# Cross attention with scores and values as three products of rounded high and low parts

**Profile.** How to read it: one execution, slowest core, us unless ns; L and a number is a source line. 1 busy time by engine, 2 the same in 40 slices (tenths; PEclk the granted TensorE clock), 3 DMA queues, 4 the chain that set the end, 5 groups by cost and what they waited for, 6 DMA issues and landing times.

```text
span 1251.8 us, 20871 instructions
## 1 busy us (share of the span) xinstructions
PE 1224.1 (98%) x8351; PEld 993.9 (79%) x8351; DVE 662.9 (53%) x809; ACT 555.1 (44%) x756; POOL 553.1 (44%) x270
## 2 busy tenths in 40 slices
PE   8999999889999999999999999999999999999997
PEld 6787777779888877888888888888787777887876
DVE  7877568755657332463152251344678765442832
ACT  5444553444644334532132222235243479885242
POOL 4333227634766312844444444446443332333454
PEclk9999999999999999999999999999999999999998
DMA  7552112111263211323322232223422421122231
GB/s 265 195 167 85 67 53 83 53 37 38 74 215 101 84 49 42 112 85 101 101 88 98 101 101 88 97 101 101 143 86 83 126 68 68 52 68 70 99 100 69
DMA packets 35387, 119.40 MB, mean 95 GB/s; under 512 B 4576, under 2 KB 4832, under 8 KB 34912
## 3 DMA queue, kind: packets, MB, share of 16 engines
q1 hardware_dynamic: 30624, 105.99, 25.1%
q10 hardware_dynamic: 4672, 12.13, 3.0%
HBM read 110.50 MB, written 2.10 MB: 90 GB/s over the span
## 4 chain that ended last, share of the span: by engine, by line
PE 86%; DVE 8%; ACT 3%; issue 2%; DMA 0%; POOL 0%; ACTq 0%; DVEq 0%
PE banks L1540 21%; PE banks L1541 21%; PE banks L1542 21%; PE banks L1565 2%; PE banks L1566 2%; PE banks L1567 2%; PE banks L2080 1%; PE banks L2096 1%; PE banks L2194 1%; PE banks L2179 1%; PE banks L1812 1%; DVE vv L958 1%; PE banks L1611 1%; PE banks L1822 1%; PE banks L1790 1%
## 5 line engine op out<-in xcount | busy, mean ns | idle before, releaser
L425 POOL TENSOR_TENSOR w_lo<-w_raw,w_hi 128x1024 fp32r<-128x1024 f32 (+1 forms) x143 | 347.3, 2429 | 486.4 <-ACT w_hi L508 486.4
L508 ACT ACTIVATE w_hi<-w_raw 128x1024 fp32r<-128x1024 f32 (+1 forms) x143 | 150.9, 1055 | 298.9 <-PE banks L1542 195.2
L1542 PE MATMUL banks<-a_hi,w_lo 128*128 128x512 f32 x608 | 237.0, 390 | 0.0
L1540 PE MATMUL banks<-a_hi,w_hi 128*128 128x512 f32 x560 | 221.9, 396 | 0.2 <-DVE qk L958 0.2
L1541 PE MATMUL banks<-a_lo,w_hi 128*128 128x512 f32 x560 | 218.1, 389 | 0.0
L1542 PE MATMUL banks<-b_hi,w_lo 128*128 128x512 f32 x384 | 149.4, 389 | 0.0
L425 POOL TENSOR_TENSOR w_lo<-w_raw,w_hi_mlp 128x1024 fp32r<-128x1024 f32 x36 | 87.3, 2426 | 108.0 <-ACT w_hi_mlp L508 108.0
L958 DVE TENSOR_TENSOR x_res<-banks,x_res 128x512 f32<-128x512 f32 x62 | 42.9, 692 | 172.7 <-PE banks L1542 170.0
L1542 PEld LDWEIGHTS banks<-a_hi,w_lo 128*128 128x128 f32 x608 | 114.1, 188 | 24.3
L1540 PEld LDWEIGHTS banks<-a_hi,w_hi 128*128 128x128 f32 x560 | 105.1, 188 | 27.2 <-issue 5.5
L1541 PEld LDWEIGHTS banks<-a_lo,w_hi 128*128 128x128 f32 x560 | 105.3, 188 | 21.1 <-issue 0.2
(11 more groups left out here) (413 smaller groups left out, 2356.8 us busy)
## 6 DMA issues: line engine op xcount, KB each, us to landing
w_raw<-in_weights SPq DMA_DIRECT2D x187, 512.0 KB, 3.2
decay<-in_decay ACTq DMA_DIRECT2D x1, 2048.0 KB, 8.2
rot<-raw SPq DMA_DIRECT2D x32, 64.0 KB, 2.6
x_res<-in_x ACTq DMA_DIRECT2D x4, 512.0 KB, 4.3
x_in<-in_x SPq DMA_DIRECT2D x3, 512.0 KB, 7.6
consts<-in_consts SPq DMA_DIRECT2D x1, 1093.0 KB, 11.5
q_twice<-q_twice ACTq DMA_DIRECT2D x8, 128.0 KB, 3.1
k_stack<-qk_lo ACTq DMA_DIRECT2D x8, 128.0 KB, 2.5
```

The source lines that it names most:

```text
L425: nc.gpsimd.tensor_tensor(o, a, b, op).then_inc(S(name), 1)
L508: return nc.scalar.activation(o, a, f, **kw)
L1540: mm(o, high[:, w], hi[:, kc, :], start=kc == first, stop=False)
L1542: done = mm(o, w_lo[:, s % 4, w], hi[:, kc, :], start=False, stop=kc == last)
```

**Timings so far.**

| what | number |
|---|---|
| median of the runs | 1251.03 us |
| the profiled execution: time, span | 1253.7 us, 1251.8 us |
| TensorE matmul busy | 1224.1 us (98%) |
| VectorE, ScalarE, GpSimd busy | 662.9, 555.1, 553.1 us |
| share of TensorE in the chain that ended last | 86% |
| mean granted clock of TensorE | 0.995 |
| ScalarE's copy of 128 x 512, of 128 x 1024 | 0.63 us, 1.06 us |
| VectorE's operation on 128 x 512 | 0.69 us |
| GpSimd's subtraction of 128 x 1024 | 2.43 us |

**Reference program.**

```python
def memory_cross_attention(h, mem_n, w_q, w_kv, w_o):
    q = (h @ w_q).reshape(B, S, XATTN_HEADS, XATTN_HEAD_DIM)
    k, v = jnp.split(mem_n @ w_kv, 2, axis=-1)
    ...
    s = jnp.einsum('bshd,bmhd->bhsm', q, k) * (XATTN_HEAD_DIM ** -0.5)
    prob = jax.nn.softmax(s, axis=-1)
    o = jnp.einsum('bhsm,bmhd->bshd', prob, v).reshape(B, S, D_MODEL)
    return o @ w_o
```

**Patch.** The keys, the values, the queries and the transposed probabilities are each held as a rounded high part and a low part (fp32r), and scores and values become three fp32r products each. ScalarE writes the high parts; GpSimd writes the low parts of keys and values, VectorE those of queries and probabilities. The odd slabs' high parts are written later in ScalarE's order.

```diff
 # GpSimd, in its loop over slabs, behind the low part of slab s
+                if s == S_XQ + 3:
+                    for j in range(2):
+                        pool.wait_ge(S("mem_hi_ready"), KC + j + 1)
+                        mul(keys_of(mem_k_lo, j), keys_of(mem_k, j), keys_of(mem_k_hi, j).bitcast(F32), "mem_lo_ready", ALU.subtract)
+                if s == S_XQ + 4:
+                    for m in range(2):
+                        pool.wait_ge(S("mem_hi_ready"), KC + 2 + m + 1)
+                        mul(mem_v_lo[:, m, :], mem_v[:, m, :], mem_v_hi[:, m, :].bitcast(F32), "mem_lo_ready", ALU.subtract)
 # ScalarE
+            def xq_high(n):
+                if n >= 4:
+                    act.wait_ge(S("scores_done"), 2 * (n // 2) - 2)
+                act.wait_ge(S("tile_taken"), S_XQ + n + 1)
+                actv(xq_hi[:, n % 4, :], xq[:, n % 2, :], copy).then_inc(A("q_hi_ready"), 1)
+            def memory_split():
+                act.wait_ge(S("mem_scaled"), KC + 10)
+                for j in range(2):
+                    actv(keys_of(mem_k_hi, j), keys_of(mem_k, j), copy).then_inc(A("mem_hi_ready"), 1)
+                for m in range(2):
+                    actv(mem_v_hi[:, m, :], mem_v[:, m, :], copy).then_inc(A("mem_hi_ready"), 1)
             for s in range(S_XQ, S_XO):
-                split_hi(s + 2)
+                if (s - S_XQ) % 2 == 0:
+                    split_hi(s + 2)
+                    if s == S_XQ:
+                        memory_split()
+                xq_high(s - S_XQ)
                 if (s - S_XQ) % 2 == 1:
                     h = (s - S_XQ) // 2
                     if h >= 1:
                         xattn_transposed(h - 1)
+                    split_hi(s + 2)
                     xattn_exp(h)
 # VectorE
+            def xq_low(n):
+                ...
+                dve.wait_ge(S("q_hi_ready"), 16 + n + 1)
+                tt(xq_lo[:, n % 4, :], xq[:, n % 2, :], xq_hi[:, n % 4, :].bitcast(F32), ALU.subtract).then_inc(D("q_lo_ready"), 1)
+            def xattn_prob_lo(h):
+                for m in range(MEM // P):
+                    dve.wait_ge(S("prob_t_ready"), 2 * h + m + 1)
+                    tt(prob_t_lo[:, h % 2, m, :], psum[4 + m][:], prob_t[:, h % 2, m, :].bitcast(F32), ALU.subtract).then_inc(D("prob_lo"), 1)
             for s in range(S_XQ, S_XO):
                 dve.wait_ge(S("slab_done"), s + 1)
-                stt(xq[:, s - S_XQ, :], psum[s % 2][:], 256.0 ** -0.5, rstd[:], ...)
+                if s >= S_XQ + 2:
+                    dve.wait_ge(S("q_hi_ready"), 16 + s - S_XQ - 1)
+                stt(xq[:, s % 2, :], psum[s % 2][:], 256.0 ** -0.5, rstd[:], ...)
+                xq_low(s - S_XQ)
                 if (s - S_XQ) % 2 == 1:
                     h = (s - S_XQ) // 2
+                    if h >= 1:
+                        xattn_prob_lo(h - 1)
                     xattn_softmax(h)
 # TensorE
             def xscores(h):
-                ... (16 passes of full precision, 128 x 256)
+                def rows(t, d, low):
+                    o = psum[2 + t // 2][:, (t % 2) * MEM:(t % 2 + 1) * MEM]
+                    n, c = 2 * h + d, slice(t * P, (t + 1) * P)
+                    if low:
+                        return mm(o, xq_lo[:, n % 4, c], mem_k_hi[:, n, :], start=False, stop=d == 1)
+                    mm(o, xq_hi[:, n % 4, c], mem_k_hi[:, n, :], start=d == 0, stop=False)
+                    return mm(o, xq_hi[:, n % 4, c], mem_k_lo[:, n, :], start=False, stop=False)
+                for first in range(2):
+                    for d in range(2):
+                        pe.wait_ge(S("q_hi_ready"), 16 + 2 * h + d + 1)
+                        for k in range(2):
+                            rows(2 * k + first, d, False)
+                        pe.wait_ge(S("q_lo_ready"), 16 + 2 * h + d + 1)
+                        for k in range(2):
+                            last = rows(2 * k + first, d, True)
+                            ...
             def xout(h):
                 if h >= 1:
                     pe.wait_ge(S("a_lo_ready"), 2 * KC + 2 * h)
+                else:
+                    pe.wait_ge(S("mem_lo_ready"), KC + 4)
                 for d in range(2):
                     for m in range(MEM // P):
-                        pe.wait_ge(S("xprob_t_ready"), 2 * h + m + 1)
-                        last = mm(psum[6 + d][:], mem_v[...], prob_t[:, h % 2, m, :], start=m == 0, stop=m == 1)
+                        pe.wait_ge(S("prob_t_ready"), 2 * h + m + 1)
+                        mm(psum[6 + d][:], mem_v_hi[:, m, values(d)], prob_t[:, h % 2, m, :], start=m == 0, stop=False)
+                        mm(psum[6 + d][:], mem_v_lo[:, m, values(d)], prob_t[:, h % 2, m, :], start=False, stop=False)
+                for d in range(2):
+                    for m in range(MEM // P):
+                        pe.wait_ge(S("prob_lo"), 2 * h + m + 1)
+                        last = mm(psum[6 + d][:], mem_v_hi[:, m, values(d)], prob_t_lo[:, h % 2, m, :], start=False, stop=m == 1)
                     last.then_inc(S("xo_done"), 1)
 # TensorE, the third query slab
                 elif s == S_XQ + 2:
                     begin(s)
-                    part(s, b_hi, b_lo, range(2))
-                    pe.wait_ge(S("tile_taken"), S_XQ + 2)
+                    part(s, b_hi, b_lo, range(4))
+                    pe.wait_ge(S("mem_lo_ready"), KC + 2)
                     xscores(0)
-                    part(s, b_hi, b_lo, range(2, KC)).then_inc(S("slab_done"), 1)
+                    part(s, b_hi, b_lo, range(4, KC)).then_inc(S("slab_done"), 1)
```

More of the change, by code:

```diff
@@ L229, in hybrid_blocks @@
         mem_next = at("mem_next", 200, [P, EARLY - 2, MEM])
-        xq = at("xq", 158, [P, KC, T])
+        mem_k_hi = at("mem_k_hi", 54, [P, KC, MEM], F32R)
+        mem_k_lo = at("mem_k_lo", 94, [P, KC, MEM], F32R)
+        mem_v_hi = at("mem_v_hi", 166, [P, MEM // P, DM], F32R)
+        mem_v_lo = at("mem_v_lo", 102, [P, MEM // P, DM], F32R)
+        xq = at("xq", 50, [P, 2, T])
+        xq_hi = at("xq_hi", 158, [P, 4, T], F32R)
+        xq_lo = at("xq_lo", 174, [P, 4, T], F32R)
         prob = at("prob", 190, [P, 2, TT, MEM])
-        prob_t = at("prob_t", 198, [P, 2, MEM // P, T])
+        prob_t = at("prob_t", 198, [P, 2, MEM // P, T], F32R)
+        prob_t_lo = at("prob_t_lo", 182, [P, 2, MEM // P, T], F32R)
         m_hi = at("m_hi", 158, [P, KC, T], F32R)
@@ L333, in state, with keys_of @@
             return ak_tile(f, 0)[:, 0, 0, :] if c == 1 else ST[:, c, f, :]
+        def keys_of(a, j):
+            return a[:, 4 * j:4 * j + 4, :].rearrange("p k m -> p (k m)")
         def mem_raw(k):
@@ L779, in xattn_transposed @@
                 for m in range(MEM // P):
-                    act.wait_ge(S("xprob_t_done"), 2 * h + m + 1)
-                    actv(prob_t[:, h % 2, m, :], psum[4 + m][:], copy).then_inc(A("xprob_t_ready"), 1)
+                    act.wait_ge(S("prob_t_done"), 2 * h + m + 1)
+                    actv(prob_t[:, h % 2, m, :], psum[4 + m][:], copy).then_inc(A("prob_t_ready"), 1)
             def xattn_out(h):
@@ L833, in attn_exp @@
                     if i >= 2 and k == 0:
-                        act.wait_ge(S("p2_t_done"), i - 1)
+                        act.wait_ge(S("prob_t_done"), 2 * XH + i - 1)
                     actv(p2[:, i % 2, k, :], psum[2 + k][:], exp, bias=max2[:, k:k + 1],
@@ L839, in attn_t @@
                 for k in range(2):
-                    act.wait_ge(S("p2_t_done"), i + 1)
+                    act.wait_ge(S("prob_t_done"), 2 * XH + i + 1)
                     if i % 2 == 0 and i >= 2 and k == 0:
@@ L843, in attn_t @@
                     actv(p2_t[:, 2 * k:2 * k + 2, (i % 2) * 256:(i % 2) * 256 + 256],
-                         psum[4 + k][:].rearrange("p (c t) -> p c t", c=2), copy).then_inc(A("p2_t_ready"), 1)
+                         psum[4 + k][:].rearrange("p (c t) -> p c t", c=2), copy).then_inc(A("prob_t_ready"), 1)
             def stack(f, k):
@@ L856, in head_stack @@
             def head_stack(f):
-                act.wait_ge(S("q_lo_ready"), 16 + 2 * f + 2)
-                act.wait_ge(S("q_hi_ready"), 16 + 2 * f + 2)
+                act.wait_ge(S("q_lo_ready"), 24 + 2 * f + 2)
+                act.wait_ge(S("q_hi_ready"), 24 + 2 * f + 2)
                 for k in range(2):
@@ L1285, in _ @@
             cp(m_tok, psum[6][:, 0:4]).then_inc(D("column_ready"), 1)
+            marks["mem_scaled"] = KC
             def memory_scaled(n):
                 for k in {1: (4, 5), 2: (0,), 3: (1,), 4: (2,), 5: (3,)}.get(n, ()):
-                    step(tt(mem_k[:, k, :], mem_raw(k), mem_rs[:], ALU.mult))
+                    tt(mem_k[:, k, :], mem_raw(k), mem_rs[:], ALU.mult).then_inc(D("mem_scaled"), 1)
                 if 1 <= n <= 4:
                     m, k = (n - 1) // 2, (n - 1) % 2
-                    step(ts(mem_v[:, m, k * 512:(k + 1) * 512], psum[2 + 2 * m + k][:], m_tok[:, 2 * m:2 * m + 1], None, ALU.mult))
```

(41 more changed lines are left out.)

**Estimate beforehand.** TensorE, never idle long in the cross attention, sets the end by its own time and new waits. A wait of 8.8 us less 5.4 gained, plus 1.5 for the clock, gave 1256 us, 8 in 10 between 1251.5 and 1260.

**After the run.** Slower: a run takes 0.65% more time than it did.

The kernel became slower: 1260.89 us, the median of 4 runs, against 1251.66 us for the kernel before in 4 runs beside it. The ratio is 1.0065, with a 95% interval from 1.0053 to 1.0077, which is 8.1 us of 1251.66 (6.6 to 9.6). The profiled execution took 1258.85 us with a span of 1257.0 us, the shortest of the four.

A forecast was written before the change was run, and what follows sets the result against it.

The forecast's parts named there:

- The wait: First head's scores, in the third query slab: TensorE waits 8.8 us for the keys' low parts, which no later work fills.
- The strongest way to no loss: ScalarE's copies hold nothing up, GpSimd starts at 421.4 us, the wait is 5.9 us, the gain pays: 1251.5 us.
- The clock's term: TensorE's long stop can lower its granted clock: 1.5 us added, an estimate between nothing and 3 us.
- The gain: TensorE's shorter scores and values, with an idle step removed: 1.3 to 1.4 us a head, 5.4 us for four.
- the wait for the values' low parts: TensorE's wait in cross attention for the values' low parts: claimed to be covered by slabs, with nothing added.

**Why the prediction was right, and where its sum was off.**

The main cause of the slower time: the first head's scores need the low parts of the keys, GpSimd makes them only behind the low part of the fourth query slab's weights, and TensorE, which bounds this stage, waits 8.6 us for them. With GpSimd's two subtractions moved one slab earlier, and nothing else, the kernel took 0.9995 of the time before (0.998 to 1.0011) in place of 1.0065 (1.0053 to 1.0077), and the wait fell to 0.2 us.

The forecast of 1256 us was a loss of 4.9 us, and the measured loss is 8.1 us by the ratio. The median of 1260.89 us lies just above the forecast's upper end of 1260 us. From the 1251.03 us that the forecast started from, the ratio gives 1259.2 us, just under it.

- The wait was forecast as 8.8 us, summed from the steps in front of it: four copies of the memory, two copies of queries with VectorE's steps between, the rounding, GpSimd's weights and its two subtractions. It measured 8.6. Step for step the trace of the changed kernel has that order, each with about the duration that the trace before showed for it.
- The strongest way to no loss was that ScalarE's copies hold nothing up, with a wait of 5.9 us that the gain pays for. With that hold taken away the wait was 6.0 us, so its size was right. A gain of 2.9 us (below) would not have paid for it.
- The clock's term was an estimate of 1.5 us, between nothing and 3. It measured 1.6, and that it came so near is partly luck: with TensorE kept busy through the stop by products that nothing reads, the granted clock stayed at 1.00 and the first scores took 2.86 us in place of 4.49.
- The gain was mis-sized, and this is the step that failed: 5.4 us for four heads, 1.3 to 1.4 each. (Its two terms, 0.54 for the scores and 0.9 for the values, make 1.44.) The traces give 2.9 by subtraction: 8.6 of wait and 1.6 of clock, less the 7.3 us by which the stage grew. That is why the measured loss is 8.1 us by the ratio (7.3 by the stage) and not the 4.9 of the forecast's sum.

The gain fell short in two places. The values were put at 3.6 us a head before, from a row whose end is that of the last record, although the next slab's weights are loaded before it ends. From load to load it was 3.2 us, and a pause of 0.2 us followed; in a kernel with the values' half of the change alone it was 2.76 us, near the 2.7 of the forecast. That kernel's stage became 2.6 us shorter, 0.65 a head, where 0.9 was forecast. The scores were put at 3.44 us before and 2.9 after. That held for the first head apart from its stop: it took 2.86 us when the clock was kept up. For the fourth head of the changed kernel they still take 3.33 us, because TensorE waits inside them, first for the second query's high part (ready at 480.33 us) and then for its low part (at 481.11 us):

```profile
479.49 0.19 PEld L2144 LDWEIGHTS banks<-mem_k_hi,xq_hi 128*128 128x128 f32 x1
479.70 0.63 ACT L528 ACTIVATE xq_hi<-xq 128x512 fp32r<-128x512 f32 x1 [4.36 <-DVE xq L1006]
...
480.38 0.19 PEld L2144 LDWEIGHTS banks<-mem_k_hi,xq_hi 128*128 128x128 f32 x1
480.42 0.69 DVE L998 TENSOR_TENSOR xq_lo<-xq,xq_hi 128x512 fp32r<-128x512 f32 x1 [0.80 <-ACT xq_hi L528]
...
481.16 0.30 PEld L2143 LDWEIGHTS banks<-mem_k_hi,xq_lo 128*128 128x128 f32 x2 [0.25 <-DVE xq_lo L998]
...
482.82 0.19 PEld L2178 LDWEIGHTS banks<-prob_t,mem_v_hi 128*128 128x128 f32 x1
```

Before, the second head's scores run from 435.29 to 438.63 us by the same measure, 3.34. So the scores' half gained next to nothing there, even without the stop: a query must now pass VectorE, ScalarE and VectorE again before its last product, and the eight transposes that stand in front of the scores do not cover that. The forecast had no such wait in its sum. It also held the wait for the values' low parts to be covered; in the second head of the changed kernel TensorE waited 0.3 us for them, a small part of the shortfall.

With the keys' low parts moved earlier the time could not be told from that of the kernel before, where 3 us less was expected: the first head's scores then wait 1.0 us for the second query, held up on VectorE by a subtraction that took 2.56 us while GpSimd worked.

**What to carry to other kernels.**

Before splitting an operand, write down behind which step of which engine its low part will be made, and when its first reader comes; a loop of GpSimd that goes by slabs makes its earliest free place easy to miss, and moving one line was worth 8 us here. Measure the halves of a change by themselves: here the values' half gained 2.6 us of the stage, and the scores' half gave part of that back even without the long stop. A saving on the engine that sets the end is read from the first weight load to the next stage's first weight load, not from a record's modelled end. A stop of the engine costs more than its length when the clock falls in it.

**What the runs showed of the hardware.**

TensorE's granted clock went from 1.00 to 0.50 during the 8.6 us stop and came back at 433.5 us, 3.8 us after the products had begun again. The clock fell to 0.50 also after three short waits of TensorE, 1.9 us in all and 1.0 us at the longest, between 444.0 and 447.1 us of the kernel in which ScalarE wrote the values' high parts later. The Trainium skill ("TensorE: Matmul & The Clock Gate", Part 1) says that the clock has two levels, 1.2 and 2.4 GHz, and that an idle engine goes to the lower; the windows agree, with 0.50 and 1.00.

VectorE's subtraction of 128 x 512 with both operands in SBUF took 0.69 us when GpSimd stood still, and up to 2.56 us while GpSimd subtracted. In these rows the one that began later paid: in the kernel with the keys' low parts moved earlier VectorE's subtraction at 436.03 us took 0.69 us, and GpSimd's subtraction begun at 436.1 us took 2.88 us in place of the 2.3 us that it took beside an idle VectorE. An operation of VectorE with one operand in PSUM stayed at 0.69 us beside GpSimd's work: in the same kernel it did so at 434.64 us, with GpSimd busy from 433.29. The Trainium skill ("SBUF — State Buffer", Who interferes with whom) says that an instruction of VectorE with two SBUF inputs contends with one of GpSimd that reads SBUF, and that one with at most one such input does not; these rows agree with it.
